# Rounding and splitting the conv result ahead of the last but one unit's exponentials and input products

**Profiler page.** How to read it: one execution, slowest core, us unless ns; L and a number is a source line. 1 busy time by engine, 2 the same in 40 slices (tenths; PEclk the granted TensorE clock), 3 DMA queues, 4 the chain that set the end, 5 groups by cost and what they waited for, 6 DMA issues and landing times.

```text
span 596.8 us, 8546 instructions; the slowest of 8 cores (588.6 to 596.8 us)
## 1 busy us (share of the span) xinstructions
PE 550.9 (92%) x3118; PEld 490.2 (82%) x3118; DVE 470.4 (79%) x876; ACT 330.0 (55%) x530; POOL 315.4 (53%) x223
## 2 busy tenths in 40 slices
PE   5687999999998999998599799999999999999992
PEld 3257878976997999996477599999999999999981
DVE  0622599999899998999998588776776776776876
ACT  2122467227999699999823744454454444344341
POOL 0033698933351474226113897757656666666565
PEclk9998999989999899999799899999999999999997
DMA  8989994402234163441847044544444444444311
GB/s 223 323 284 274 304 299 184 175 1 71 72 143 143 65 208 119 142 177 40 292 167 293 7 158 155 176 142 141 141 142 141 142 142 145 138 142 147 136 71 70
DMA packets 23626, 94.53 MB, mean 158 GB/s; under 512 B 2720, under 2 KB 2976, under 8 KB 21280
## 3 DMA queue, kind: packets, MB, share of 16 engines
q1 hardware_dynamic: 22576, 90.31, 45.3%
q10 hardware_dynamic: 1008, 3.67, 1.8%
HBM read 92.92 MB, written 1.05 MB: 157 GB/s over the span
## 4 chain that ended last, share of the span: by engine, by line
PE 56%; DVE 19%; ACT 10%; DMA 7%; issue 3%; SPq 2%; POOL 1%; POOLq 0%; ACTq 0%; DVEq 0%
PE ps L589 36%; DVE work L1289 8%; PE ps L818 8%; PE ps L764 6%; DMA work<-w_ada 5%; DVE work L1634 4%; PE ps L714 4%; ACT work L928 3%; DMA work<-w_mix 2%; DVE work L1302 2%; ACT work L941 1%; ACT work L948 1%; SPq L495 1%; PE ps L719 1%; ACT L928 1%
## 5 line engine op out<-in xcount | busy, mean ns | idle before, releaser
L1709 POOL TENSOR_TENSOR ring<-work,ring 128x1024 fp32r<-128x1024 f32 x82 | 197.4, 2420 | 178.6 <-ACT ring L876 137.1
L589 PE MATMUL ps<-x,ring 128*128 128x384 f32 (+1 forms) x1344 | 247.4, 343 | 7.4 <-ACT work L989 3.5
L589 PEld LDWEIGHTS ps<-x,ring 128*128 128x128 f32 x1344 | 240.9, 191 | 14.5 <-issue 10.3
L1634 DVE SCALAR_TENSOR_TENSOR work<-ps,work 128x252 f32<-128x252 f32 (+1 forms) x352 | 167.1, 480 | 55.0 <-ACT work L1145 44.8
L589 PE MATMUL ps<-x,keep 128*128 128x260 f32 (+2 forms) x864 | 115.4, 295 | 3.7 <-DVE work L1302 2.9
L589 PEld LDWEIGHTS ps<-x,keep 128*128 128x128 f32 x864 | 112.7, 193 | 5.4 <-issue 4.4
L876 ACT ACTIVATE ring<-work 128x1024 fp32r<-128x1024 f32 x82 | 86.3, 1055 | 35.9 <-DMA work<-w_mix 19.2
L1731 POOL TENSOR_SCALAR work<-work,mod 128x260 f32<-128x260 f32 x64 | 45.3, 724 | 55.6 <-DMA work<-x_slot 55.6
L1145 ACT ACTIVATE work<-ps,work 128x256 f32<-128x256 f32 x44 | 24.8, 564 | 73.3 <-PE ps L589 73.3
L1289 DVE SCALAR_TENSOR_TENSOR work<-ps,pars,work 128x384 f32<-128x384 f32 x100 | 55.2, 607 | 0.8
L818 PE MATMUL ps<-ring,x 128*128 128x512 f32 x216 | 52.6, 392 | 0.0
(11 more groups left out here) (185 smaller groups left out, 543.5 us busy)
## 6 DMA issues: line engine op xcount, KB each, us to landing
work<-w_up SPq DMA_DIRECT2D x44, 512.0 KB, 3.4
work<-w_ada SPq DMA_DIRECT2D x32, 512.0 KB, 8.8
work<-w_mix SPq DMA_DIRECT2D x24, 512.0 KB, 7.4
work<-w_down SPq DMA_DIRECT2D x22, 512.0 KB, 3.5
work<-x_slot SPq DMA_DIRECT2D x8, 1040.0 KB, 6.1
work<-w_ada SPq DMA_DIRECT2D x8, 1024.0 KB, 18.5
work<-gate ACTq DMA_DIRECT2D x7, 512.0 KB, 4.3
work<-rows SPq DMA_DIRECT2D x2, 1024.0 KB, 6.8
```

The costliest lines, as they stand in the source:

```text
L589: mm = pe.matmul(dst, w[:, a, k * P:(k + 1) * P], x[:, b, k, lo:lo + n], start=k == 0 and i == 0, stop=k == KT - 1 and i == 2)
L1634: v.scalar_tensor_tensor(out=part, in0=z_of(p, s)[:, dr:dr + OWN // GRID_W, at:at + w], scalar=tap_w[:, p, s, k:k + 1], in1=part, op0=ALU. ...
L1709: g.tensor_tensor(hi[:, 1], land[LAND_OF[i]], hi[:, 0].bitcast(F32), ALU.subtract)\
```

**Starting point.**

- median of 3 runs: 598.08 us (597.3 to 598.46)
- the profiled execution's own time: 598.64 us
- its span, slowest core (core 0): 596.8 us; the other cores 588.6 to 596.0 us
- mean granted TensorE clock, core 0: 0.972; the other cores 0.946 to 0.957
- busy, share of the span: PE 92%, PEld 82%, DVE 79%, ACT 55%, POOL 53%
- chain that ended last, by engine: PE 56%, DVE 19%, ACT 10%, DMA 7%
- chain, the lines of this case: PE L764 6%, PE L589 36%, PE L818 8%

**Computes.**

```python
h = x * (1 + sc1) + sh1
cv, cg, rx, rg = split(h @ w_in)
y_cv = silu(layer_norm(dwconv31(cv * sigmoid(cg))))
xr = dwconv4(rx)
r, i = sigmoid(xr @ wa + ba), sigmoid(xr @ wx + bx)
a = exp(-8 * r * softplus(-lam)); u = sqrt(1 - a * a) * (i * xr)
y_rg = (scan(a, u, forward) + scan(a, u, backward)) * gelu(rg)
m = concat(y_cv, y_rg) @ w_out
x = layer_norm(alpha * x + g1 * m)
z = dwconv3x3((x * (1 + sc2) + sh2) @ ffn_up)
x = layer_norm(alpha * x + g2 * ((z_u * gelu(z_g)) @ ffn_down))
```

**Change tried.** ScalarE's two Copy activations that round `conv` into y16 move from behind the loop into its last pass, between the last `first_tap` and `decay_exp` of the last but one unit, with their two waits. VectorE's `y_split` of `conv` moves from behind `scans(NU - 2)` into the last pass of its loop, behind `taps_of(q, 1)`, and so ahead of `inputs(NU - 2)`; the function's definition moves up, unchanged.

```diff
--- before.py
+++ after.py
@@ -1044,6 +1044,11 @@
                     first_tap(q, [2])
                 decay_tanh(u)
                 first_tap(q, [3] if q == NB - 1 else [2])
+                if q == NB - 1:
+                    a.wait_ge(csilu, GT)
+                    a.wait_ge(rx_mm, GT * NB)
+                    for x, hi in zip(pieces(conv), y_pieces(y16[:, 0, 0:GT, :])):
+                        a.activation(hi, x, ACT.Copy).then_inc(conv_hi, 1)
                 decay_exp(u)
                 if q < NB - 1:
                     first_tap(q, [3])
@@ -1066,10 +1071,6 @@
                                      bias=cln_b[:, g:g + 1]).then_inc(csilu, 1)
                 if q - OUT_AT in range(GT):
                     high(AT[(W_OUT, q - OUT_AT)])
-            a.wait_ge(csilu, GT)
-            a.wait_ge(rx_mm, GT * NB)
-            for x, hi in zip(pieces(conv), y_pieces(y16[:, 0, 0:GT, :])):
-                a.activation(hi, x, ACT.Copy).then_inc(conv_hi, 1)
             gates_out(NU - 1)
             decay_tanh(NU - 1)
             decay_exp(NU - 1)
@@ -1425,6 +1426,12 @@
                 v.wait_ge(rx_mm, GT * (NB - 1 if k < 2 else NB))
                 v.tensor_copy(w_out2[:, k, 0], land[LAND_OF[i]]).then_inc(w2_hi, 1)
 
+            def y_split(src, groups, hi_done, lo_done):
+                v.wait_ge(csilu, GT)
+                v.wait_ge(hi_done, 2)
+                for x, hi, lo in zip(pieces(src), y_pieces(y16[:, 0, groups, :]), y_pieces(y16[:, 1, groups, :])):
+                    v.tensor_tensor(lo, x, hi.bitcast(F32), ALU.subtract).then_inc(lo_done, 1)
+
             for q in range(SLOT0 + 1, NB):
                 u = UNITS_OF[q - 2][-1]
                 if q == SLOT0 + 1:
@@ -1452,6 +1459,7 @@
                 if q == NB - 1:
                     w_out2_high(1)
                     taps_of(q, 1)
+                    y_split(conv, slice(0, GT), conv_hi, conv_lo)
                 if q == SLOT0 + 3:
                     v.wait_ge(cvar_mm, 1)
                     v.tensor_scalar(conv_r, ps[:, 5, 0:WIN], EPS, None, ALU.add).then_inc(cvar_out, 1)
@@ -1481,15 +1489,8 @@
                 v.tensor_tensor(w_out2[:, k, 1], land[LAND_OF[AT[(W_OUT2, k)]]], w_out2[:, k, 0].bitcast(F32),
                                 ALU.subtract).then_inc(w2_lo_v, 1)
 
-            def y_split(src, groups, hi_done, lo_done):
-                v.wait_ge(csilu, GT)
-                v.wait_ge(hi_done, 2)
-                for x, hi, lo in zip(pieces(src), y_pieces(y16[:, 0, groups, :]), y_pieces(y16[:, 1, groups, :])):
-                    v.tensor_tensor(lo, x, hi.bitcast(F32), ALU.subtract).then_inc(lo_done, 1)
-
             inputs(NU - 2)
             scans(NU - 2)
-            y_split(conv, slice(0, GT), conv_hi, conv_lo)
             gated_x(NU - 1)
             inputs(NU - 1)
             scans(NU - 1)
```

**Outcome.** New time over old: 0.9946, so faster.

| | before | after |
|---|---|---|
| time, median of 5 runs | 598.27 us (597.3 to 598.46) | 594.3 us (593.85 to 596.04) |
| ratio after to before | | 0.9946, 95% interval 0.9926 to 0.9966 |
| profiled execution's own time | 598.64 us | 593.85 us |
| span of its slowest core | 596.8 us (core 0) | 592.1 us (core 5) |
| mean granted TensorE clock over the cores | 0.946 to 0.972 | 0.949 to 0.983 |

The kernel became faster by 0.54%, that is 3.2 us by the ratio (the two medians lie 4.0 us apart).

What follows compares the result with a forecast made beforehand. TensorE's late start was taken to bound; of about 5 us earlier start some 2.6 us stay, since VectorE's chain then bounds: 598.1 - 2.5 = 595.6 us, range 593.6 to 597.8 us.

Steps and rivals of the forecast that it cites:

- TensorE's wait lies on the path: Ahead of the conv half TensorE stands still 7.84 us; the path to the end goes through its late start.
- ScalarE's rounding costs nothing where it now stands: ScalarE's two roundings (1.57 us) move ahead of exponentials and root; the root comes 1.6 us later, unnoticed by VectorE.
- the clash with GpSimd: GpSimd's subtraction (3.28 us) delays VectorE's second subtraction instead of the input product: 2 us less there, later VectorE work unmoved.
- of 5 us only 2.6 stay: Conv half starts about 5 us earlier; VectorE's last subtraction (311.49) then bounds, first output tile at about 312.9, not 315.57.
- the last group's six products: End of the recurrent half: the last channel group multiplied only from 311.5 on, 6 x 0.236 = 1.4 us.
- what follows shifts with the first tile: Residual, norms, transposes and FFN hang on the first output tile and shift with it, by some 2.6 us.
- The way to the other side: Short waits inside the recurrent half lower TensorE's clock; losses above 2.6 us give 599.5 us; slower was given 0.06.
- two losses of 1.4 us to the clock: After the long wait 72 products took 18.41 us, 1.4 more than 72 x 0.236; two such losses or more.
- a scan delayed by GpSimd: Part of the slower case: the scan comes later if GpSimd delays VectorE twice; no size of its own.

**Why the prediction was right, and where it was a little off.**

The main cause: TensorE stood still for 7.84 us ahead of the conv half's 72 products until VectorE had subtracted their low part, and now stands still for 2.85 us. Behind the end of VectorE's last taps the products start at 4.15 us instead of 9.14 on all eight cores. With everything else of the change kept, but the products held until VectorE's scan of the last but one unit is done (9.09 us), the kernel took 0.9995 of the time before (639.34 against 639.63 us, on a chip with a lower clock, where that test was made): the gain hangs on TensorE's start. Of these 5.0 us only 2.4 us arrive at the first residual, since TensorE then waits for VectorE's last low part, which did not move (30.79 and 30.82 us).

- **That TensorE's wait lies on the path, and not VectorE's chain.** Right. In the kernel before, a VectorE made faster by cutting two weight subtractions from 1024 to 4 columns changed nothing (639.38 against 639.63 us on the chip with the lower clock); the first residual waited 4.25 to 5.10 us for TensorE all the same.
- **That ScalarE's rounding costs nothing where it now stands, and that the clash with GpSimd only moves.** Right. ScalarE's root ended at 273.07 us and the input product that uses it began at 276.73. The clash left the input product (3.25 us before, 1.23 after) and fell on the low part (1.83 us before, 4.17 after), and VectorE's last low part ends 30.79 us behind those taps before and 30.82 after. The Trainium skill, GPSIMD Engine Reference, section 1 "Specifications", says that the two engines share their SBUF interfaces and contend when a VectorE instruction has two SBUF inputs; the trace agrees: the second subtraction ran on until 275.56 us, 1.08 us behind the end of GpSimd's at 274.48, about its own length (1.22 us for 1024 columns).
- **That of 5 us only 2.6 stay, because VectorE's chain then bounds.** Right: the first residual moved from 35.10 to 32.70 us behind the end of VectorE's last taps, by 2.4. With the products held 2.6 us longer, until the input product was done, on a chip at the usual clock, the residual came at 32.81 instead of 32.65 and the FFN at 55.30 instead of 55.29. The cores of the changed kernel say it too: two whose conv half took 16.66 us and four with 18.2 had the residual at the same 32.6 to 32.7 us. One term was a little small: the forecast set the end of the last group's six products, put at 1.4 us, against the start of the residual before; from their start to the residual it was 1.79 us (302.32 to 304.11).
- **That what follows shifts with the first tile.** Nearly: the FFN's first product came 2.6 us earlier, but from there to the end the median core took 260.05 instead of 259.49 us. On core 0 the granted clock was 0.75 in the first 11 us of the FFN (0.85 before), and its first 48 products took 11.15 us instead of 10.16. They took 11.1 to 11.5 us on four of the eight cores after, and over 11 us on one before. Whether that comes of the change is not shown.
- **The way to the other side, a lower clock behind the new short waits.** It was there, on one core of eight in each of two profiles. On core 3 TensorE waited 2.85 us ahead of the third channel group's products, where core 0 waited 1.24, the granted clock then fell to 0.50, which is 1.2 GHz, and the last 45 products took 13.13 us instead of 10.49; its residual came at 33.92. In a second profile of the same kernel core 1 waited 2.89 us, the last 45 products took 13.03 us, and the residual came at 34.09. Core 5 of the first profile waited as long (2.87 us) and stayed at 1.00, so the wait alone doesn't decide it. The forecast's price for this way, 599.5 us, is more than its own terms give: two losses of 1.4 us to the clock against a gain of 2.6 make 598.3, and the rest, for a scan delayed by GpSimd, was never sized; GpSimd delayed VectorE once, and its last low part was not late. Windows of the kernel after, core 3 (stretch, us, busy us of each engine, granted clock, DMA share, GB/s):

```profile
294.50:299.00 4.50, 4.50 (x17) 2.68 (x15) 4.46 (x8) 0.62 (x2) 0.00 (x0) 1.00 0.25 92
299.00:304.60 5.60, 1.70 (x8) 1.06 (x7) 5.57 (x11) 2.18 (x5) 0.00 (x0) 0.89 0.30 94
304.60:308.00 3.40, 3.40 (x8) 2.72 (x9) 1.42 (x2) 0.56 (x1) 2.37 (x1) 0.50 0.91 330
308.00:318.00 10.00, 9.72 (x38) 7.54 (x37) 9.58 (x15) 1.82 (x3) 2.38 (x1) 0.89 0.95 326
```

The Trainium skill, TensorE: Matmul & The Clock Gate, section "What's actually happening", says that the clock gate passes half or all of the pulses, depending on how busy TensorE has been; the 0.50 and the 1.00 of these windows agree.

The forecast was 595.6 us; measured were 594.3, and 593.87 in a second comparison (0.993 of before, 0.9905 to 0.9954). By the two ratios that is a gain of 3.2 and 4.2 us, where the earlier residual and FFN explain 2.4 to 2.6. The rest shows in the slowest core alone. In the second comparison (15 executions before, 7 after) the median of the eight cores' spans fell from 592.1 to 589.7 us, by 2.4, as much as the residual moved; the slowest core's fell from 596.0 to 592.1, by 3.9. Why the slowest core gained more isn't shown.

In the profiled executions VectorE's last taps ended on the latest core at 280.68 us before and at 277.00 and 276.28 us after, which is ahead of the change, while the median core had them at 275.8 before and at 275.9 and 274.7 after; a single profile of the kernel before was taken at this clock. So the forecast had the stretch right to a few tenths of a us; that the time fell 1.3 us below the forecast comes from the part that isn't explained.

**What to carry to other kernels.**

When the engine on the critical path waits for a small operation at the end of another engine's queue, look at when that operation's inputs were ready: here the buffer was free 13.6 us before the low part was taken (TensorE's last product with w_rx ended at 274.36 us, the subtraction began at 287.93; the conv result was ready earlier still), and moving it ahead of a long chain cost that chain nothing, because the clash with GpSimd only changed its place. Before counting the whole wait as a gain, find what the same engine waits for next: here VectorE's last low part, at a time that did not move, capped 5.0 us at 2.4. And once the bound has passed to the other engine, a further earlier start (or a faster conv half) is worth almost nothing: 0.16 us for the last 2.6. The next us then lies in that engine's chain, though how much of it is to be had was not measured at the usual clock.

**What the runs showed that was not expected.**

- The kernel before took 639.63 us instead of 598 us on a chip with a lower granted clock. With the conv half's start at 6.76 us behind the end of the last taps, the conv half took 20.3 us there and seven of eight cores waited 1.11 to 3.23 us for TensorE at the first residual; with the same start and 18.7 us at the usual clock, the wait was 0.71 to 1.65 us. So how much slack the start has depends on the clock.
- With the weight subtraction ahead of it cut from 1024 to 4 columns, VectorE's last low part waited 0.61 us for ScalarE's rounding of the same group, so that cut brought less than its own length.
- The same wait of 2.85 or 2.87 us in the recurrent half left the clock at 1.00 on core 5 and at 0.50 afterwards on core 3 of the changed kernel.
